# Two-layer encoder trunk: the first mixer's output projection in three split passes, norm scales moved to the drains, convolutions one head per block, and attention interleaved with its queries

**Profiler page.** One profiled execution on the slowest core, in us unless ns is written; L12 is line 12 of the kernel. 1 busy time (PEld: TensorE's weight loads), 2 busy tenths in 40 slices (PEclk: granted clock), 3 DMA queues, 4 the chain that ended last, 5 costly groups with the idle time before them and its releaser, 6 DMA issues.

```text
span 2014.7 us, 21092 instructions
## 1 busy us (share of the span) xinstructions
PE 1731.2 (86%) x7868; PEld 1224.8 (61%) x7868; DVE 821.5 (41%) x1279; ACT 507.8 (25%) x893; POOL 517.8 (26%) x332
## 2 busy tenths in 40 slices
PE   6997987699989989884999489989979898849995
PEld 3875776388854776552544368868864675525443
DVE  2166685644442032231222331669980322312223
ACT  2034434544321111210000210544441113100002
POOL 3432341144300033201000244446740332010001
PEclk9998888799988999996999699999999999969997
DMA  4321700000001432008999512221102320079994
GB/s 173 103 85 63 256 17 1 0 1 1 1 1 63 146 126 83 1 0 306 365 371 353 187 42 104 83 83 43 51 34 94 125 84 0 1 304 365 366 361 146
DMA packets 43720, 251.39 MB, mean 125 GB/s; under 512 B 3968, under 2 KB 8576, under 8 KB 26112
## 3 DMA queue, kind: packets, MB, share of 16 engines
q1 hardware_dynamic: 31344, 204.29, 27.7%
q0 software_dynamic: 7696, 29.36, 4.0%
q10 hardware_dynamic: 4608, 16.78, 2.0%
HBM read 207.94 MB, written 40.89 MB: 124 GB/s over the span
## 4 chain that ended last, share of the span: by engine, by line
PE 72%; DVE 13%; ACT 5%; issue 4%; DMA 3%; POOL 3%; DVEq 0%; SPq 0%; ACTq 0%; POOLq 0%
PE banks L1823 11%; PE banks L275 7%; PE banks L276 7%; PE banks L277 7%; PE banks L219 7%; PE banks L1833 5%; PE banks L343 3%; DVE work L466 3%; PE banks L362 2%; PE banks L216 2%; PE banks L178 2%; PE banks L1840 2%; PE banks L1560 1%; PE banks L351 1%; PE banks L1429 1%
## 5 line engine op out<-in xcount | busy, mean ns | idle before, releaser
L275 PE MATMUL banks<-x_hi,w_hi 128*128 128x512 f32 x752 | 302.1, 402 | 22.4 <-DVE w_lo L233 10.2
L276 PE MATMUL banks<-x_lo,w_hi 128*128 128x512 f32 x752 | 296.0, 394 | 0.0
L277 PE MATMUL banks<-x_hi,w_lo 128*128 128x512 f32 x752 | 295.6, 393 | 0.0
L245 POOL TENSOR_TENSOR w_lo<-ring,w_hi 128x2048 fp32r<-128x2048 f32 x42 | 197.4, 4699 | 288.7 <-DVE w_hi L239 288.7
L1823 PE MATMUL banks<-ring,proj 128*128 128x512 f32 x512 | 227.0, 596 | 0.0
L275 PEld LDWEIGHTS banks<-x_hi,w_hi 128*128 128x128 f32 x752 | 143.5, 191 | 62.2 <-issue 19.8
L261 POOL TENSOR_TENSOR x_lo<-hT,x_hi 128x512 fp32r<-128x512 f32 x48 | 71.3, 1516 | 365.0 <-ACT x_hi L253 267.6
L276 PEld LDWEIGHTS banks<-x_lo,w_hi 128*128 128x128 f32 x752 | 143.6, 191 | 31.3 <-issue 2.1
L1823 PEld LDWEIGHTS banks<-ring,proj 128*128 128x128 f32 x512 | 95.2, 191 | 109.5 <-issue 107.4
L277 PEld LDWEIGHTS banks<-x_hi,w_lo 128*128 128x128 f32 x752 | 143.3, 190 | 30.3
L312 DVE COPY proj<-banks 128x512 f32 (+3 forms) x49 | 31.2, 636 | 308.6 <-PE banks L277 267.0
(11 more groups left out here) (407 smaller groups left out, 2890.4 us busy)
## 6 DMA issues: line engine op xcount, KB each, us to landing
ring<-in_wst SPq DMA_DIRECT2D x71, 1024.0 KB, 4.8
ring<-in_moe SPq DMA_DIRECT2D x32, 2048.0 KB, 9.7
ring<-in_moe SPq DMA_DIRECT2D x32, 1024.0 KB, 11.5
proj<-sorted_rows SPq DMA_DIRECT2D x32, 512.0 KB, 4.4
sorted_rows<-proj ACTq DMA_DIRECT2D x32, 512.0 KB, 9.3
sorted_rows<-con POOLq DMA_DIRECT2D x1, 12288.0 KB, 54.5
xT<-in_x SPq DMA_DIRECT2D x1, 2048.0 KB, 9.9
out_x<-hT SPq DMA_DIRECT2D x8, 256.0 KB, 2.2
```

Source lines behind the costliest of these rows:

```text
L245: nc.gpsimd.tensor_tensor(w_lo[b % RING][:, :], ring[:, b % RING, :], w_hi[b % RING][:, :], ALU.subtract).then_inc(S("w_split"), 1)
L275: nc.tensor.matmul(bk[:, :], wh[:, t, sl], x_hi[:, t, :], start=(t == 0), stop=False)
L276: nc.tensor.matmul(bk[:, :], wh[:, t, sl], x_lo[:, t, :], start=False, stop=False)
L277: mm = nc.tensor.matmul(bk[:, :], wl[:, t, sl], x_hi[:, t, :], start=False, stop=(t == DT - 1))
```

**Timings so far.**

| | before |
|---|---|
| median of 3 runs | 2018.92 us (2018.7 to 2018.99) |
| profiled execution, own time | 2016.92 us |
| its span | 2014.7 us |
| PE busy / PEld busy | 1731.2 us (86%) / 1224.8 us (61%) |
| DVE busy | 821.5 us (41%) |
| ACT busy | 507.8 us (25%) |
| POOL busy | 517.8 us (26%) |
| PE share of the chain that ended last | 72%, DVE 13%, ACT 5%, POOL 3% |

**Reference program.**

```python
def rms_norm(x, gain):
    y = xf * lax.rsqrt(jnp.mean(xf * xf, axis=-1, keepdims=True) + NORM_EPS)
    return (y * gain.astype(F32)).astype(x.dtype)

def deltanet_rwkv_mixer(h, w_in, ...):            # layer 0
    proj = h @ w_in                               # 1024 x (A_COLS + B_COLS)
    qkv = jax.nn.silu(causal_short_conv(p_a[..., :3 * A_WIDTH], conv_w))
    q = l2_normalize(split_heads(q, A_HEADS, A_HEAD_DIM)) * (A_HEAD_DIM ** -0.5)
    k = l2_normalize(split_heads(k, A_HEADS, A_HEAD_DIM))
    ...                                           # decay and beta from 8 columns of proj
    o_a = gated_delta_rule_chunked(q, k, v, log_alpha, beta)
    ...
    o_b = rwkv7_recurrence(r, decay_b, kb, vb, kk, iclr)
    ...
    o = jnp.concatenate([o_a, o_b], axis=-1).astype(h.dtype)
    return o @ w_out                              # 1024 x 1024

def memory_cross_attention(h, mem_n, wq, wkv, wo):
    q = (h @ wq).reshape(bsz, s, XA_HEADS, XA_HEAD_DIM)      # 4 heads of 256
    k, v = jnp.split(mem_n @ wkv, 2, axis=-1)
    scores = jnp.einsum('bthd,bmhd->bhtm', q, k).astype(F32) * (XA_HEAD_DIM ** -0.5)
    p = jax.nn.softmax(scores, axis=-1).astype(v.dtype)
    o = jnp.einsum('bhtm,bmhd->bthd', p, v).reshape(bsz, s, d)
    return o @ wo

# trunk: x += mixer(rmsnorm(x)); x += xattn(rmsnorm(x), rmsnorm(mem)); x += hmoe(rmsnorm(x))
# layer 0's mixer is the one above, layer 1's is HGRN2 (4096 input columns), one last RMS norm
```

**Modification.**

- The stream's parts are made from the residual stream xT times the gain, ahead of the norm: ScalarE makes the high part, VectorE the low part. The reciprocal root (now in a tile of its own) is multiplied in where VectorE drains the PSUM banks; VectorE drains both halves. This holds for the input projections of both mixers and for the queries of both attentions.
- The first block of each mixer's input projection is multiplied ahead of that norm's sum; x comes in four transfers behind the first block of weights; the decay and beta columns are computed from xT.
- Convolutions go one head per block beside blocks 2 to 13; query and key heads are scaled one per block.
- The first mixer's output projection is split in three passes. The parts of its eight input tiles are made during the last turn of the recurrence, and the projection waits for the tiles one by one.
- Attention: scores of one head are computed between the queries of the next ones, with more PSUM banks for the output and two buffers for the turned probabilities.
- In layer 0's expert stage the first blocks of the second mixer are fetched after the third of four gathers; the last quarter's norm sum comes behind the first block.

```diff
-SPLIT = [(B_IN, 15), (B_XA0 + 8, 8), (B_CIN, 16), (B_XA1 + 8, 8)]
+SPLIT = [(B_IN, 15), (B_AOUT, 4), (B_XA0 + 8, 8), (B_CIN, 16), (B_XA1 + 8, 8)]
...
+        K_IN, K_AOUT, K_CIN, K_XQ, K_XO = 0, 1, 4, (2, 5), (3, 6)
+        WHOLE = {N_MEM: 0, N_FFN[0]: 1, N_FFN[1]: 2, N_END[1]: 3}
...
+        def side(b):
+
+            return (b + (B_AOUT <= b < B_AOUT + 4)) % 2
+
+        def split_weights_dve(dve, first, count=1):
+
+
+            for b in range(first, first + count):
                 high_part(dve, 0, b)
-                if b < first + lows:
-                    dve.wait_ge(S("w_high"), BEFORE[b] + 1)
-                    nc.vector.tensor_tensor(w_lo[b % RING][:, :], ring[:, b % RING, :], w_hi[b % RING][:, :],
-                                            ALU.subtract).then_inc(S("w_split"), 1)
-            dve.wait_ge(S("w_split"), BEFORE[first] + lows)
+                dve.wait_ge(S("w_high"), BEFORE[b] + 1)
+                nc.vector.tensor_tensor(w_lo[side(b)][:, :], ring[:, b % RING, :], w_hi[side(b)][:, :],
+                                        ALU.subtract).then_inc(S("w_split"), 1)
+            dve.wait_ge(S("w_split"), BEFORE[first] + count)
+
+        def high_part_act(act, b):
+            act.wait_ge(S(f"weights{b % RING}"), (b // RING + 1) * 16)
+            nc.scalar.activation(w_hi[side(b)][:, :], ring[:, b % RING, :], ACT.Copy).then_inc(S("w_high"), 1)
 
         def high_part(dve, i, b):
             dve.wait_ge(S(f"weights{b % RING}"), (b // RING + 1 + i) * 16)
-            nc.vector.tensor_copy(w_hi[b % RING][:, :], ring[:, b % RING, :]).then_inc(S("w_high"), 1)
+            nc.vector.tensor_copy(w_hi[side(b)][:, :], ring[:, b % RING, :]).then_inc(S("w_high"), 1)
+
+        def low_part(dve, b):
+            dve.wait_ge(S("w_high"), BEFORE[b] + 1)
+            nc.vector.tensor_tensor(w_lo[side(b)][:, :], ring[:, b % RING, :], w_hi[side(b)][:, :],
+                                    ALU.subtract).then_inc(S("w_split"), 1)
+            dve.wait_ge(S("w_split"), BEFORE[b] + 1)
 
         def split_weights_pool(pool, first, count):
 
             def body(i, b):
                 pool.wait_ge(S("w_high"), BEFORE[b] + RING * i + 1)
-                nc.gpsimd.tensor_tensor(w_lo[b % RING][:, :], ring[:, b % RING, :], w_hi[b % RING][:, :],
+                nc.gpsimd.tensor_tensor(w_lo[side(b)][:, :], ring[:, b % RING, :], w_hi[side(b)][:, :],
                                         ALU.subtract).then_inc(S("w_split"), 1)
             each_block(pool, first, count, body)
 
-        def split_stream_act(act, k, norm):
+        def split_stream_act(act, k, gain, ready=None):
 
             for t in range(DT):
-                act.wait_ge(S("norm_done"), DT * norm + t + 1)
-                nc.scalar.activation(x_hi[:, t, :], hT[:, t, :], ACT.Copy).then_inc(S("x_high"), 1)
-
-        def split_stream_pool(pool, k):
+                if ready:
+                    ready(t)
+                nc.scalar.activation(x_hi[:, t, :], xT[:, t, :], ACT.Copy, scale=gain[:, t:t + 1]).then_inc(S("x_high"), 1)
+
+        def split_stream_dve(dve, k, gain):
 
             for t in range(DT):
-                pool.wait_ge(S("x_high"), DT * k + t + 1)
-                if k == 0:
-                    pool.wait_ge(S("a_db"), t + 1)
-                nc.gpsimd.tensor_tensor(x_lo[:, t, :], hT[:, t, :], x_hi[:, t, :], ALU.subtract).then_inc(S("x_split"), 1)
+                dve.wait_ge(S("x_high"), DT * k + t + 1)
+                nc.vector.scalar_tensor_tensor(out=x_lo[:, t, :], in0=xT[:, t, :], scalar=gain[:, t:t + 1], in1=x_hi[:, t, :],
+                                               op0=ALU.mult, op1=ALU.subtract).then_inc(S("x_split"), 1)
...
+        def high_tile_act(act, t):
+            nc.scalar.activation(x_hi[:, t, :], hT[:, t, :], ACT.Copy).then_inc(S("x_high"), 1)
+
+        def low_tile_dve(dve, k, t):
+            dve.wait_ge(S("x_high"), DT * k + t + 1)
+            nc.vector.tensor_tensor(x_lo[:, t, :], hT[:, t, :], x_hi[:, t, :], ALU.subtract).then_inc(S("x_split"), 1)
+
+        def drain_scaled(dve, k, first, count, base):
+
+            dve.wait_ge(S("norm_rstd"), k + 1)
+            dve.wait_ge(S("tile_free0"), 2 + first)
+
+            def write(h, i, b, bk):
+                return nc.vector.tensor_tensor(tile_at(proj, base, i, b, h, first), bk[:, :], rstd, ALU.mult)
+            drain(dve, first, count, [0, 1], write)
...
-        N_A, N_IN = 8, 15
+        N_A, N_IN = 2, 15
...
-        def pair(i):
-            return [j for j in (2 * i, 2 * i + 1) if 0 <= i < 4]
-
         def delta_prep_dve(dve, step):
-            dve.wait_ge(S("tile_free0"), 2 + N_A)
-            dve.wait_ge(S("tile_free1"), 2 + N_A)
             for i in range(N_IN - N_A):
-                for j in (2 * i, 2 * i + 1):
-                    if j >= 12:
-                        continue
-                    cv, p = W[j % 2], proj[:, j, :]
-                    if j >= 2:
-                        dve.wait_ge(S("a_silu"), j - 1)
-                    step(nc.vector.tensor_scalar(cv, p, pc("conv", 4 * j + 3), None, ALU.mult))
+                if 2 <= i < 10:
+                    j = i - 2
+                    p = proj[:, j, :]
+                    dve.wait_ge(S("head_rstd"), j + 1)
+                    nc.vector.scalar_tensor_tensor(out=p, in0=p, scalar=(P ** -0.5 if j < 4 else 1.0), in1=W[6 + j % 2],
+                                                   op0=ALU.mult, op1=ALU.mult).then_inc(S("a_unit"), 1)
+                if i < 12:
+                    cv, p = W[i % 2], proj[:, i, :]
+                    for half in range(2):
+                        dve.wait_ge(S(f"tile_free{half}"), 2 + i // 2 + 1)
+                    if i >= 2:
+                        dve.wait_ge(S("a_silu"), i - 1)
+                    step(nc.vector.tensor_scalar(cv, p, pc("conv", 4 * i + 3), None, ALU.mult))
                     for s in range(1, 4):
-                        ins = nc.vector.scalar_tensor_tensor(out=cv[:, s:T], in0=p[:, 0:T - s], scalar=pc("conv", 4 * j + 3 - s),
+                        ins = nc.vector.scalar_tensor_tensor(out=cv[:, s:T], in0=p[:, 0:T - s], scalar=pc("conv", 4 * i + 3 - s),
                                                              in1=cv[:, s:T], op0=ALU.mult, op1=ALU.add)
                         if s < 3:
                             step(ins)
                     ins.then_inc(S("a_conv"), 1)
-                for j in pair(i - 2):
-
-                    if j == 6:
-                        dve.wait_ge(S("a_cols"), 1)
-                        step(nc.vector.tensor_copy(small[:, 16:80], bank[7][:, 0:64]))
-                    p = proj[:, j, :]
-                    dve.wait_ge(S("head_rstd"), j + 1)
-                    nc.vector.scalar_tensor_tensor(out=p, in0=p, scalar=(P ** -0.5 if j < 4 else 1.0), in1=W[6 + j % 2],
-                                                   op0=ALU.mult, op1=ALU.mult).then_inc(S("a_unit"), 1)
-                if i == N_IN - N_A - 1:
-                    dve.wait_ge(S("a_unit"), 8)
-                    dve.wait_ge(S("a_silu"), 12)
-                    delta_diff_dve(dve, step, 0)
                 if i == 1:
 
                     dve.wait_ge(S("rate_inputs"), 1)
@@ -488,53 +508,62 @@
                     step(nc.vector.tensor_tensor(z8, z8, l8, ALU.add))
                     step(nc.vector.tensor_scalar(z8, z8, a_neg, -1.0, ALU.mult, ALU.mult))
                     nc.vector.tensor_tensor_scan(g8, reset[0:8, :], z8, 0.0, ALU.mult, ALU.add).then_inc(S("a_decay"), 1)
-                drain_copies("dve", dve, N_A + i, 1, 1, proj, 2 * (N_A + i), T)
+                if i == 6:
+                    dve.wait_ge(S("a_cols"), 1)
+                    step(nc.vector.tensor_copy(small[:, 16:80], bank[7][:, 0:64]))
+                if i == N_IN - N_A - 1:
+                    dve.wait_ge(S("a_unit"), 8)
+                    dve.wait_ge(S("a_silu"), 12)
+                    delta_diff_dve(dve, step, 0)
+                drain_scaled(dve, 0, N_A + i, 1, 2 * (N_A + i))
...
+                if i < 12:
+                    act.wait_ge(S("a_conv"), i + 1)
+                    nc.scalar.activation(proj[:, i, :], W[i % 2], ACT.Silu).then_inc(S("a_silu"), 1)
+                if 8 <= i < 12:
+                    for half in range(2):
+                        act.wait_ge(S(f"tile_free{half}"), 2 + 8)
+                    step(nc.scalar.activation(proj[:, 4 + i, :], proj[:, 4 + i, :], ACT.Silu))
+                if i < 8:
+                    if i >= 2:
+                        act.wait_ge(S("head_summed"), i - 1)
+                    act.wait_ge(S("a_silu"), i + 1)
+                    nc.scalar.activation(W[2 + i % 2], proj[:, i, :], ACT.Square).then_inc(S("head_squared"), 1)
+                if 1 <= i < 9:
+                    j = i - 1
                     act.preload_act_table_set(LN_EXP)
-                    delta_exps_act(act, step, 0)
-                for j in pair(i - 1):
-                    if j >= 2:
```

(184 more changed lines are left out.)

154 lines of the change are left out of this document (70 added, 84 removed).

**Outcome.** Change in run time: -4.9%.

| | before | after |
|---|---|---|
| median | 2018.95 us (2018.7 to 2022.02, 4 runs) | 1921.78 us (1916.84 to 1924.91, 4 runs) |
| ratio after / before | | 0.9513, 95% interval 0.949 to 0.9536 |
| span of the profiled execution | 2014.7 us | 1923.0 us |
| PE busy | 1731.2 us | 1697.7 us (88% of the span) |
| PE idle (span less busy) | 283.5 us | 225.3 us |

The account below looks back on a forecast made before the run. It took TensorE to be kept below its split-projection pace by four kinds of stretch; input projections 30, start 12, output projection 17, boundary 14 and attention 20 summed to 93 us, so 1926 us, 8 times in 10 between 1900 and 1958.

Parts of the forecast that it names:

- Input projections: Layer 0's input blocks: convolutions in pairs held them at VectorE's pace; TensorE should set all fifteen blocks, saving 30 us.
- The rival: Input blocks: convolution-to-scale chain through ScalarE holds thirteen at 17.9 us; start, boundary, attention give nothing; 2061 us; slower: chance 0.04.
- Start: Kernel start: first split matmul waited for norm, rates and GpSimd's x_lo until 40.0; block 0 ahead of norm saves 12 us.
- The step that failed: At the kernel's start: took 40.0 us, when the wait for norm, rates and x_lo ended, as the first split matmul's start.
- Output projection: First mixer's output projection: four plain blocks 60.2 us, split 43.6, with splits made in the recurrence's tail; saves 17 us.
- The split price: Output projection: four split blocks cost 4 x 10.9 = 43.6 us.
- The plain price: Output projection before: two plain blocks took 30.09 us, so four were put at 60.2.
- Layer boundary: Between layers: 15 us of norm, x_hi and x_lo shrinks to VectorE's pace of 0.76 us a tile; saves 14 us.
- Attention: Both attentions: overlap with queries frees most of 12.7 us idle, twice, less new tail waits; 10 each, 20 us.

**Why the prediction was right in its sum and uneven in its terms.**

The prediction was 1926 us and faster; measured were 1921.8 us, a ratio of 0.9513 (0.949 to 0.9536). The main cause is that TensorE no longer stands idle, or runs at the lower clock, beside short chains of VectorE and ScalarE: its idle time fell from 283.5 to 225.3 us and its busy time from 1731.2 to 1697.7, of which the output projection's cheaper passes are 14.0. The two attentions were the largest part: with their serial order alone put back the kernel took 1963.8 us for 1921.8. Spreading the convolutions came next: with them alone back in pairs it took 1946.9 us. The output projection put back to plain float32 gave 1934.4 us.

**Input projections, predicted 30 us, measured 19.7.** Blocks 2 to 14 took 178.2 us before (57.5 to 235.7) and 158.5 after (50.4 to 208.9). That the convolutions in pairs held the stage was right; that they did so at VectorE's pace was not. In each 17.9 us VectorE worked some 12.8 and waited 5.1 for ScalarE, and 14.4 of TensorE's 14.6 us of idle time in the stage were waits for ScalarE: the bound was a chain through both engines, of which the change puts one head beside a block and not two. With the pairs alone put back the stage took 183.6 us. The size was off twice. First, the stage was costed as split matmuls alone, 10.9 us a block, though TensorE also makes head sums, a broadcast and transposes there. With the low parts of the weights on VectorE, TensorE was busy through the whole stage, and the stage took 153.3 us, 12 us above 13 x 10.88 = 141.4. So of the 36.8 us by which the stage stood above 141.4, only some 25 were to be had. Second, VectorE's work was costed by its short pieces. Beside GpSimd's subtraction of a low part (4.8 us) three convolution steps took 6.54 us for 2.32, in both kernels, and most blocks with a head sum came 11.8 to 12.8 us apart. With VectorE making the low parts they came 11.8 us apart and the stage ended 5.0 us sooner; the kernel took 1917.5 us, its interval overlapping the changed kernel's. The Trainium skill, in "SBUF — State Buffer", section "SBUF: two separate sides", says that VectorE operations with two SBUF inputs and GpSimd operations that read SBUF take one shared port pair in turn, each for its whole instruction. This trace agrees: 6.54 us beside GpSimd, 2.32 us without.

**The rival, a chain through ScalarE at 17.9 us a block, 2061 us.** The chain that it names was real, and it is what held the pairs in the kernel before, but 17.9 us was its length for two heads. With one head a block, ScalarE's two table loads of 1.28 us still in it, most blocks came 11.8 to 12.8 us apart, and once GpSimd's subtractions were gone from beside it TensorE had no idle time in the stage.

**Start, predicted 12 us, measured 7.1.** Block 1 was drained at 50.4 us for 57.5. The step that failed took 40.0 us, the end of a wait in the chain, as the start of block 0. TensorE had been multiplying it tile by tile behind GpSimd's x_lo since 34.9, and it was drained at 46.7: of its 10.9 us, 4.2 were already done. This part and the one behind the residual add below were not put back alone; they are read from the traces.

**Output projection, predicted 17 us, measured 12.2.** The split price was right: 10.9 us a block. The plain price was not: 30.09 us for the first two blocks, at a mean granted clock of 0.92, was doubled, but the other two ran at full clock in 27.5 us. With the plain blocks alone put back, the two pairs took 30.06 and 27.46 us, 14.0 more than four split blocks. The other 1.8 us fit the splits in the recurrence's tail, beside which its last tile came some 5 us later.

**Layer boundary, predicted 14 us, measured 19.1 in two parts, one of them unforeseen.** Behind the last residual add it was 8.9 us, for the reason of the start: TensorE had been working tile by tile through the 15 us, with 4.2 us of block 0 done by their end, and the norm sum now stands behind block 0 and costs 1.8 us there. Ahead of it, 10.2 us came from the expert stage's gathers. The change fetches and splits the second mixer's first blocks later. With the early fetch put back, the last store took 7.18 us for 2.94 and the stretch from the last copy to the last residual add 31.4 us for 27.8. With VectorE's early split back too, GpSimd's descriptor pieces took up to 2.72 us for 0.94, the gathers landed after 8.77 us for 6.24, and the stretch took 38.0 us, as before the change. These are readings of one trace each; the two kernels took 1924.8 and 1926.7 us, too near 1921.8 to tell. The same page and section of the Trainium skill says that GpSimd cannot write descriptors while VectorE runs an operation in a mode that takes both ports, as a float32 copy within SBUF does. The piece of 1.36 us, begun beside such a copy, agrees (0.97 without). The piece of 2.72 us began after the second copy had ended, beside the two-input subtraction alone, so in this trace the subtraction delayed it too.

**Attention, predicted 20 us, measured 18.4 and 15.9, so 34.3.** With the serial order alone put back the two took 18.7 and 20.1 us more, so the interleaving carries all of it. Each was put at 10 us, from 12.7 us of idle time less new waits. No new waits to speak of came: between the first query block and the end of the output projection TensorE's idle time fell from 15.6 to 3.3 us. A further 4.6 us were not idle time at all: TensorE was busy 128.7 us for 133.4 with the same work, with the granted clock up from 0.96 to 0.98; in the fifty microseconds of the serial softmax it had been 0.90. These figures are of layer 0's.

The sum came out by luck, because misses cancelled: start, projections, output and the boundary behind the residual add together gave 47.9 us and not 73, while the attentions gave 14.3 us more and the gathers 10.2 us that no term held; 1.5 us were lost in the second mixer, whose cause was not looked for.

**What to carry to other kernels.**

Take a stage's floor from all that its bounding engine does there, with short sums and broadcasts, and at the clock that it will have. A wait that ends late in the chain is no measure of the gain, where the engine behind it was already working tile by tile. Before calling a stage's spacing one engine's pace, add up that engine's work in it and see what it waits for. Before costing a VectorE chain by its short pieces, look at what GpSimd runs beside it, and the other way round where GpSimd issues gathers.

**What the runs showed of the hardware that was not expected.**

- Shrinking idle gaps also made the matmuls faster. With the same work, blocks 2 to 14 had TensorE busy 163.95 us at a mean granted clock of 0.93 before and 156.18 us at 0.99 after: 7.8 of the 19.7 us. In the trace of before, behind a wait of 5.1 us that ended at 740 us, split matmuls stood 0.43 us apart at first and 0.23 from 743 us on, the lower and the higher of the two levels (1.2 and 2.4 GHz).
- VectorE and GpSimd held each other in both directions: VectorE's convolution steps beside GpSimd's subtraction (6.54 us for 2.32), and GpSimd's descriptor pieces beside VectorE's split (2.72 us for 0.94), the longest of them beside a subtraction and no copy.
- VectorE's own low part of a 128x2048 block took 2.29 us, GpSimd's 4.6 to 4.8 us.
